# One mixer, its blocks in another order: latents before the second convolution half, head projections between q, k and v, convolution taps spread over the heads

## The edit

The list of blocks is put in another order: u0, cq, ckvg, u1, uq0, q, uq1, ukv0, k, ukv1, v, o and then the gates and outputs as before, where it was u0, u1, ckvg, cq, q, uq0, k, uq1, ukv0, o, ukv1, v. The small parts move with it. The mLSTM heads begin four granules earlier. The taps are handed out at one pair per granule, two at every third, from the third granule of cq on, where they were two per granule. The convolution branch's end moves into gt5 and yc0, and its last step gets a name of its own, `b5`. One activation of a single element is put ahead of ScalarE's first wait for the constants. Waits are changed to suit.

```diff
--- before.py
+++ after.py
@@ -291,23 +291,25 @@
 
         w_in = I["w_in"][0]
         half_w = B_W // 2
-        for j in range(2):
-            blocks[f"u{j}"] = [(st.add([(0, 2, half_w, chunks(w_in, k, 2, Z_UA + j * half_w, half_w)),
-                                        (half_w, 2, half_w, chunks(w_in, k, 2, Z_UG + j * half_w, half_w))], True, BANK), k, 2, BANK)
-                               for k in range(0, DC, 2)]
         N_CKV = C_KVR + C_ROPE
-        blocks["ckvg"] = [(st.add([(0, 2, N_CKV, chunks(w_in, k, 2, Z_CKV, N_CKV)),
-                                   (N_CKV, 2, 4 * A_HEADS, chunks(w_in, k, 2, Z_G, 4 * A_HEADS))], True, N_CKV + 4 * A_HEADS),
-                           k, 2, N_CKV + 4 * A_HEADS) for k in range(0, DC, 2)]
+
+        def dense_pair(name, n, n0, n1, more):
+
+            blocks[name] = [(st.add([(0, 2, n, chunks(w_in, k, 2, n0, n)), (n, 2, more, chunks(w_in, k, 2, n1, more))], True, n + more),
+                             k, 2, n + more) for k in range(0, DC, 2)]
+
+        dense_pair("u0", half_w, Z_UA, Z_UG, half_w)
         dense("cq", w_in, DC, Z_CQ, C_QR)
+        dense_pair("ckvg", N_CKV, Z_CKV, Z_G, 4 * A_HEADS)
+        dense_pair("u1", half_w, Z_UA + half_w, Z_UG + half_w, half_w)
+        dense("uq0", I["w_uq"][0], C_QR // P, 0, 384)
         dense("q", w_in, DC, Z_Q, A_W)
-        dense("uq0", I["w_uq"][0], C_QR // P, 0, 384)
-        dense("k", w_in, DC, Z_K, A_W)
         dense("uq1", I["w_uq"][0], C_QR // P, 384, 384)
         dense("ukv0", I["w_ukv"][0], C_KVR // P, 0, 512)
-        dense("o", w_in, DC, Z_O, A_W)
+        dense("k", w_in, DC, Z_K, A_W)
         dense("ukv1", I["w_ukv"][0], C_KVR // P, 512, 512)
         dense("v", w_in, DC, Z_V, A_W)
+        dense("o", w_in, DC, Z_O, A_W)
         for j in range(6):
             dense(f"gt{j}", w_in, DC, Z_GTS + j * 512, 512)
         for br, w in (("c", I["w_c_out"][0]), ("a", I["w_a_out"][0]), ("b", I["w_b_out"][0])):
@@ -431,55 +433,60 @@
         def put(name, i, what, v=0, off=0, second=False):
             (second_parts if second else first_parts)[at_slot[name, i] + off].append((what, v))
 
-        put("u1", 1, "uturn", 0)
-        put("ckvg", 1, "uturn", 1)
-        put("cq", 0, "gate1")
-        put("cq", 1, "gate1b")
-        put("cq", 1, "krope", second=True)
-        put("cq", 2, "gate2")
-        put("cq", 3, "gate3")
-        put("q", 0, "cnorm", second=True)
-        put("q", 1, "cturn")
-        put("k", 0, "qss", 0, second=True)
+        put("cq", 1, "uturn", 0)
+        put("u1", 0, "cnorm", second=True)
+        put("u1", 1, "gate1")
+        put("u1", 1, "krope", second=True)
+        put("u1", 2, "cturn")
+        put("u1", 3, "gate1b")
+        put("uq0", 1, "uturn", 1)
+        put("q", 0, "gate2")
+        put("q", 0, "qss", 0, second=True)
+        put("q", 2, "gate3")
         put("ukv0", 0, "qss", 1, second=True)
-        put("o", 0, "qrope", second=True)
+        put("k", 0, "qrope", second=True)
         put("v", 0, "kss", second=True)
         put("v", 2, "kmul")
         spacing = (0, 1, 3, 4, 5)
         for w in range(C_HEADS // 2):
             for s, off in enumerate(spacing):
                 put("v", 3, f"c{s + 1}", w, 6 * w + off)
-                if s in (1, 4):
-                    put("v", 3, f"c{s + 1}b", w, 6 * w + off, second=True)
+            put("v", 3, "c2b", w, 6 * w + 1, second=True)
         for h in range(A_HEADS):
             for s, off in enumerate(spacing):
-                put("gt0", 1, f"m{s + 1}", h, 6 * h + off)
-                if s in (0, 3, 4):
-                    put("gt0", 1, f"m{s + 1}b", h, 6 * h + off, second=True)
-        put("yc0", 1, "b1")
-        put("yc0", 1, "b2")
-        put("yc1", 0, "b3")
-        put("yc1", 1, "b4")
+                put("o", 1, f"m{s + 1}", h, 6 * h + off)
+            put("o", 1, "m1b", h, 6 * h, second=True)
+            put("o", 1, "m4b", h, 6 * h + 4, second=True)
+        put("gt5", 1, "b1")
+        put("gt5", 1, "b2")
+        put("gt5", 2, "b3")
+        put("gt5", 3, "b4")
+        put("yc0", 0, "b5")
         put("yb1", 0, "mturn", 0)
         put("out0", 1, "mturn", 1)
 
         LOOK = 4
-        TAPS0, TAPS1, TAPS2 = at_slot["u1", 2], at_slot["ckvg", 2], at_slot["v", 2]
+        HALF0, HALF1 = at_slot["cq", 2], at_slot["q", 0]
         half_taps = [[("conv", (half, tap)) for tap in range(B_TAPS)] for half in range(2)]
+        crowded = {"m2", "qrope", "kss", "kmul", "cturn", "cnorm"}
         steps = []
         for g, (name, i) in enumerate(slots):
             steps.append(("gran", (name, i)))
             if i == len(blocks[name]) - 1:
                 steps.append(("evac", name))
             steps += first_parts[g]
+            taps = []
+            for _ in range(0 if g < HALF0 else 2 if g % 3 == 0 and not crowded & {w for w, _ in first_parts[g] + second_parts[g]} else 1):
+                if half_taps[0] or half_taps[1]:
+                    ahead = g < HALF1 or len(half_taps[0]) >= len(half_taps[1])
+                    taps.append(half_taps[0 if half_taps[0] and ahead else 1].pop(0))
+            turned_last = [(w + "b", v) for w, v in first_parts[g] if w in ("c5", "m5")]
+            if turned_last:
+                steps += taps + turned_last
+                taps = []
             if g + LOOK < n_gran:
                 steps.append(("split", g + LOOK))
-            steps += second_parts[g]
-            crowded = any(what in ("m2", "qrope", "kss", "kmul") for what, _ in first_parts[g] + second_parts[g])
-            for _ in range(0 if g < TAPS0 else 1 if crowded or g < TAPS1 else 2):
-                if half_taps[0] or half_taps[1]:
-                    ahead = g < TAPS1 or len(half_taps[0]) >= len(half_taps[1])
-                    steps.append(half_taps[0 if half_taps[0] and ahead else 1].pop(0))
+            steps += second_parts[g] + taps
         assert not half_taps[0] and not half_taps[1]
 
         parity = {name: i % 2 for i, name in enumerate(order)}
@@ -543,6 +550,8 @@
             act.dma_start(m.rows[:, :], I["v_rows"]).then_inc(rows_in, 16)
             act.dma_start(m.sel[:, :, :], I["c_sel"]).then_inc(rows_in, 16)
             act.dma_start(m.wr[:, :, :], I["w_router"][0].rearrange("(k p) n -> p k n", p=P)).then_inc(m.wr_in, 16)
+            act.wait_ge(pad_ready, 1)
+            act.activation(csm[:, 0, 0, 0:1], upad[:, 0, 0:1], ACT.Copy)
             act.wait_ge(const_in, 32)
             norm_hi_act(act, m, 0, NB4, xhi, col(m, "mix"), xhi_ready, 0, range(0, 2))
             st.split_hi(act, 0)
@@ -684,6 +693,7 @@
                         act.activation(silu[:, c, :], ps[:, (SA, SB)[c // 2], (c % 2) * SEQ:(c % 2 + 1) * SEQ], ACT.Silu,
                                        bias=col(m, "ln_b")[:, c:c + 1],
                                        scale=col(m, "ln_g")[:, c:c + 1]).then_inc(silu_ready, 1)
+                elif what == "b5":
                     act.wait_ge(st.used, last_gran("gt5") + 1)
                     for c in range(4):
                         act.wait_ge(silu_ready, c + 1)
@@ -743,7 +753,7 @@
                     mm.then_inc(irow_ps, 1)
                 elif what == "cturn":
                     pe.wait_ge(cnorm_ready, 2 * T)
-                    pe.wait_ge(upad_ready, 4)
+                    pe.wait_ge(upad_ready, 2)
                     for c in range(5):
                         for t in range(T):
                             src = cq[:, t, c * P:(c + 1) * P] if c < 3 else ckv[:, t, (c - 3) * P:(c - 2) * P]
@@ -751,6 +761,8 @@
                     mm.then_inc(cturn_ps, 1)
                 elif what == "uturn":
                     pe.wait_ge(u_ready, T * (v + 1))
+                    if v == 1:
+                        pe.wait_ge(clo_ready, 5)
                     for c in (2 * v, 2 * v + 1):
                         for t in range(T):
                             mm = pe.transpose(ps[:, (SC, SD)[v], (c % 2) * SEQ + t * P:(c % 2) * SEQ + (t + 1) * P],
@@ -805,7 +817,7 @@
                     if v == 0:
                         pe.wait_ge(qrope_ready, 1)
                         pe.wait_ge(kh_ready, 1)
-                        pe.wait_ge(clo_ready, 5)
+                        pe.wait_ge(upad_ready, 4)
                     else:
                         pe.wait_ge(yclo, v)
                     for j in range(2):
@@ -1113,7 +1125,7 @@
                     for t in range(T):
                         dve.tensor_scalar(u[:, t, :], ps[:, (SA, SB)[t], :], bmv[:, t, 0:1], brstd[:, t:t + 1],
                                           ALU.subtract, ALU.mult).then_inc(bn_ready, 1)
-                elif what == "b4":
+                elif what == "b5":
                     for c in range(4):
                         dve.wait_ge(ybhi, c + 1)
                         dve.tensor_tensor(ylo["b"][:, c, :], silu[:, c, :], yhi["b"][:, c, :].bitcast(F32),
```

## What the kernel has to compute

```python
def _mixer(x, cos, sin, norm_g, w_in, ...):
    xn = _rmsnorm(x, norm_g)
    z = xn @ w_in
    a_q, a_k, a_v, a_o, a_g, b_glu, c_q, c_kv, c_kr, gts = jnp.split(z, IN_OFFSETS, axis=-1)
    # branch a: chunkwise mLSTM, 4 heads of 128, gates from a_g
    h = _rmsnorm(h_fw + h_bw, a_norm_g[:, None, :])
    h = h.transpose(0, 2, 1, 3).reshape(B, S, A_WIDTH) * jax.nn.sigmoid(a_o)
    y_a = h @ w_a_out
    # branch b: gated depthwise convolution, 31 taps over 512 channels
    u_a, u_g = jnp.split(b_glu, 2, axis=-1)
    u = u_a * jax.nn.sigmoid(u_g)
    u = lax.conv_general_dilated(u, conv_w[:, None, :], ..., feature_group_count=B_WIDTH) + conv_b
    y_b = jax.nn.silu(_layernorm(u, conv_ln_g, conv_ln_b)) @ w_b_out
    # branch c: latent attention, 8 heads of 96
    qh = (_rmsnorm(c_q, cq_norm_g) @ w_uq).reshape(B, S, C_HEADS, C_QK_DIM)
    kv = (_rmsnorm(c_kv, ckv_norm_g) @ w_ukv).reshape(B, S, C_HEADS, C_NOPE + C_VDIM)
    ...
    y_c = o.transpose(0, 2, 1, 3).reshape(B, S, C_HEADS * C_VDIM) @ w_c_out
    g = jax.nn.sigmoid(gts).reshape(B, S, N_BRANCHES, D_MODEL)
    return (g[..., 0, :] * y_a + g[..., 1, :] * y_b + g[..., 2, :] * y_c) @ w_out
```

## Where the time went without the edit

| what | before |
|---|---|
| time, median of 3 runs | 1604.17 us (1603.77 to 1605.51) |
| the profiled execution's own time, its span | 1604.28 us, 1602.2 us |
| busy share over the span: PE, PEld, DVE, ACT, POOL | 82%, 53%, 32%, 32%, 14% |
| the mixer | about the first 310 us |
| matmuls of the mixer, L169 to L171 | 272 on each line, 402, 387 and 387 ns |

### Its profile

How to read it: one execution, slowest core, us unless ns; L and a number is a source line. 1 busy time by engine, 2 the same in 40 slices (tenths; PEclk the granted TensorE clock), 3 DMA queues, 4 the chain that set the end, 5 groups by cost and what they waited for, 6 DMA issues and landing times. The chain is left out here.

```text
span 1602.2 us, 17980 instructions
## 1 busy us (share of the span) xinstructions
PE 1314.9 (82%) x7072; PEld 850.1 (53%) x7072; DVE 517.6 (32%) x881; ACT 519.1 (32%) x782; POOL 218.8 (14%) x133
## 2 busy tenths in 40 slices
PE   7898999888666666666666666999999999999998
PEld 6776787642111112222221122577888878778886
DVE  5897558520000000000000000363333445643333
ACT  5564655321000111111100001544444456653442
POOL 0000000000000000000000000273323163223221
PEclk9999999899999999999999889999999999999999
DMA  7464335789999999999999999855565544355550
GB/s 237 131 181 139 107 118 184 303 369 427 427 426 426 426 426 426 426 426 426 426 426 426 426 427 426 310 161 173 181 194 183 184 166 158 106 184 183 183 170 27
DMA packets 122778, 446.73 MB, mean 279 GB/s; under 512 B 8680, under 2 KB 61288, under 8 KB 98160
## 3 DMA queue, kind: packets, MB, share of 16 engines
q1 hardware_dynamic: 121104, 445.29, 72.7%
q10 hardware_dynamic: 1632, 0.88, 0.2%
HBM read 445.10 MB, written 1.05 MB: 278 GB/s over the span
## 5 line engine op out<-in xcount | busy, mean ns | idle before, releaser
L1383 PE MATMUL ps<-sb_e_ring,sb_hT 128*32 128x512 f32 x768 | 198.3, 695 | 70.9 <-DMA sb_e_ring<-w_e_down 70.2
L1368 PE MATMUL ps<-sb_e_ring,sb_consts 128*32 128x384 f32 x1024 | 98.6, 508 | 119.1 <-DMA sb_e_ring<-w_e_up 119.1
L169 PE MATMUL ps<-net_whi,sb_xhi 128*128 128x512 f32 x480 | 190.5, 397 | 4.3 <-DVE sb_xlo L242 3.3
L171 PE MATMUL ps<-net_whi,sb_xlo 128*128 128x512 f32 x480 | 187.8, 391 | 0.0
L170 PE MATMUL ps<-net_wlo,sb_xhi 128*128 128x512 f32 x480 | 187.5, 391 | 0.0
L1383 PEld LDWEIGHTS ps<-sb_e_ring,sb_hT 128*32 128x32 f32 x768 | 50.9, 125 | 206.8 <-issue 198.6
L1310 ACT ACTIVATE sb_xs<-ps 128x512 f32<-128x512 f32 x16 | 9.6, 597 | 457.9 <-PE ps L1383 457.9
L1752 ACT ACTIVATE net_whi<-sb_ring 128x2048 fp32r<-128x2048 f32 x64 | 122.4, 1916 | 64.0 <-PE ps L171 61.8
L1456 DVE TENSOR_TENSOR sb_sg<-ps,sb_sg 128x384 f32<-128x384 f32 x16 | 8.9, 558 | 376.8 <-PE ps L1368 376.8
L1368 PEld LDWEIGHTS ps<-sb_e_ring,sb_consts 128*32 128x32 f32 x1024 | 28.1, 111 | 189.2 <-DMA sb_e_ring<-w_e_up 160.6
L1765 POOL TENSOR_TENSOR net_wlo<-sb_ring,net_whi 128x2048 fp32r<-128x2048 f32 x20 | 92.2, 4610 | 215.4 <-ACT net_whi L1752 215.4
(11 more groups left out here) (349 smaller groups left out, 1986.3 us busy)
## 6 DMA issues: line engine op xcount, KB each, us to landing
sb_ring<-w_e_gate SPq DMA_DIRECT2D x64, 1536.0 KB, 38.4
sb_e_ring<-w_e_up SPq DMA_DIRECT2D x64, 1536.0 KB, 38.9
sb_e_ring<-w_e_down SPq DMA_DIRECT2D x32, 3072.0 KB, 36.7
sb_ring<-ffn_w_gu SPq DMA_DIRECT2D x88, 512.0 KB, 4.6
sb_ring<-ffn_w_down SPq DMA_DIRECT2D x22, 1024.0 KB, 5.0
sb_mix_ring<-w_in SPq DMA_DIRECT2D x40, 512.0 KB, 3.7
sb_ring<-a_w_in SPq DMA_DIRECT2D x8, 1024.0 KB, 14.4
sb_ring<-kv_w SPq DMA_DIRECT2D x8, 1024.0 KB, 5.1
```

Of the source, the lines that this page charges most:

```text
L169: pe.matmul(out, hi, whi, start=start, stop=False)
L171: return pe.matmul(out, lo, whi, start=False, stop=stop)
L1368: mm = pe.matmul(ps[j * CAP:(j + 1) * CAP, GATE if i < 4 else UP, 0:FJ], xgs[:, k, :], place(i)[:, q * E_FF + j * FJ:q * E_FF + (j + 1) * FJ],
L1383: mm = pe.matmul(ps[j * CAP:(j + 1) * CAP, DOWN[h], :], hT[:, b, j * CAP:(j + 1) * CAP], place(i)[:, q, b * D + h * BANK:b * D + (h + 1) * ...
```

## Expected

TensorE was taken to bound the mixer, except where it waits for VectorE. Gains of 13 us idle, 5 clock and 1 start, less 3 of new waits, made 16 us: 1588 us, between 1581 and 1598.

## Timing with the edit

Faster: a run takes 1.1% less time than it did.

| what | before | after |
|---|---|---|
| time, median | 1604.81 us (1603.77 to 1605.51, 4 runs) | 1587.14 us (1586.74 to 1588.84, 4 runs) |
| ratio after to before | | 0.9892, 95% interval 0.9875 to 0.9910 |
| span of the profiled execution | 1602.2 us | 1584.9 us |
| first matmul of the projections starts | 12.41 us | 12.17 us |
| first attention head's turn starts | 130.1 us | 105.3 us |

The account below looks back on a forecast made before the run.

Parts of the forecast that it names:

- TensorE bounds the mixer, except where it waits for VectorE: Mixer, 44 to 136 us: TensorE sets the pace; its idle time of 15.7 us is waiting for VectorE.
- VectorE no longer falls behind, so the head wait should mostly go: First attention head: fewer taps cut VectorE to about 2.3 us per granule, so the 6.4 us wait mostly goes.
- The gate chain gets more granules, so its wait goes too: Gates' cumulative sum: two granules more before TensorE needs it, so the 5.3 us wait goes.
- 13 us of idle time gained, 3 us of new waits: Mixer: 13 us of TensorE's 15.7 us idle time gained, against 3 us of new waits together.
- the forecast one before uq0: Before uq0, which follows the turn of the latents by one granule: a new wait, part of 3 us together.
- The forecast wait at the turn of the convolution's second half: Convolution input's second half, turned right after its sigmoid: a new wait, part of 3 us together.
- The heads, which were to lose time by sharing VectorE with the taps: Attention heads: sharing VectorE with the taps brings new waits, part of 3 us together.
- 5 us of clock: Outer stretches of 44 to 136 us: low clock loses at most 3.5 + 3.1 us; 5 us comes back.
- 1 us at the start: Start-up: the early activation takes the 1.28 us table load out; 1 us gained.
- What follows the mixer begins when it ends: Behind the mixer: the work there begins when the mixer ends, so the 16 us gain reaches the end.
- The rival, heads slowed by taps for about 1609 us: Heads: taps delay each small step by a tap pair, costing more than 20 us; slower by over 0.2%, chance 0.04.

## Looking back

### Why the prediction was right, and which of its terms were off

**Main cause.** The change is faster by 17.7 us (1587.14 against 1604.81 us) because TensorE idles less in the mixer, 7.8 us instead of 20.4 from the first projection to the last matmul, and is busy 4.2 us less for the same matmuls, mostly because a stretch at the low clock is gone (0.67 from 55.2 to 65 us before, behind a wait of 5.3 us; 1.00 after). The idle time had two causes that add up: convolution taps, put at two pairs per granule into VectorE's list, and dependent steps (gates, latents) hung too few granules ahead of TensorE's use of them. Spreading the taps alone gave 8.4 us, lengthening the gate and latent chains alone 4.4 us, and both in the old block order 15.0 us. The new order with two pairs of taps per granule, which there begin eight granules later, gave 13.7 us. The back half of the new order (projections interleaved, heads and the convolution's end earlier) brought nothing that can be seen: with it put back, the kernel took 1587.52 us.

**"TensorE bounds the mixer, except where it waits for VectorE."** Right: in the changed kernel TensorE is busy for 264.3 of the mixer's 272.1 us. At the gates the wait reached further back: VectorE itself stood idle for 2.76 us there until ScalarE had loaded two tables, and with the taps spread alone the gates' wait only fell from 5.3 to 4.5 us.

**"VectorE no longer falls behind, so the head wait should mostly go."** Right in the outcome, 6.4 us to 2.5 us, and shown by its opposite: with the two pairs per granule put back into the changed kernel the wait was 6.4 us again and the time 1590.75 us. The reason was put too strongly. VectorE is still full from 80 to 100 us, 9.97 us in each 10; what changed is that it reaches the sum of the keys' squares 4.4 us instead of 0.5 us before TensorE runs out of matmuls. From that sum to the head's first turn the chain takes 6.96 us either way, 3.03 us of it in GpSimd's power function, and the 2.5 us that are left are what the lead does not cover.

**"The gate chain gets more granules, so its wait goes too."** Right, but the argument lacked a step. With the gates alone moved later in the old order, the wait went and the one for the latents grew from 2.4 to 5.6 us: 1603.06 us, 1.4 us gained of a 5.3 us wait. The gain needed the latents' distance as well, and the lighter VectorE.

**13 us of idle time gained, 3 us of new waits.** Up to the first head the net of 10 us is what was measured: idle time from 44 us to its turn fell from 15.6 to 5.5 us, with one new wait among it, the forecast one before uq0 (2.5 us). The forecast wait at the turn of the convolution's second half did not show. The heads, which were to lose time by sharing VectorE with the taps, gained instead: idle time after the first head's turn fell from 4.4 to 2.1 us. So the idle time gained, apart from the start, was 12.4 us in all, 2.4 us more than forecast, and that 2.4 us came mostly from a place where a cost had been expected.

**5 us of clock.** Measured as 4.2 us less busy time for the same matmuls, about 3.2 us of it, by an estimate from the granted clock, behind the gates' wait, where the clock was 0.67 for 9.8 us and is now 1.00, the full 2.4 GHz. The forecast also counted on the low clock at the first head, and that did not come back: behind a wait of only 2.5 us the next 9.9 us ran at 0.84 as they had behind 6.4 us, with 43 matmuls in either.

**1 us at the start.** This term was wrong. The 1.28 us table load did leave the chain, but ScalarE then waited 1.03 us for the first weights, and the first projection matmul started 0.24 us earlier. The Trainium skill, "ScalarE: Activation LUTs", What ACT_TABLE_LOAD costs, gives about 1283 ns for the load, and the trace agrees with 1.28 us. The drain of about 1380 ns that the page adds to it does not show here: the load starts at 8.00 us and its activation at 9.30 us. The step that failed is that the whole duration was counted, without asking what ScalarE would wait for next.

**"What follows the mixer begins when it ends."** Right, to about 0.5 us: the span shrank by 17.3 us, the mixer by 16.85.

**The rival, heads slowed by taps for about 1609 us.** Refuted by the same 2.1 us of idle time among the heads.

The sum of 16 us came close to the 16.8 us that the traces show partly by luck, because errors cancelled: 2.4 us too little in idle time against 0.8 us too much each at the clock and at the start.

Between the old block order with taps and chains mended and the changed kernel lie 2.7 us by the ratios to before and 2.0 us in the traces, of which 1.5 us is more idle time. The waits at the later heads alone are 1.9 us longer there, so they account for it in size. That the changed place of the heads' last steps on VectorE removes them is likely and not shown.

### What to carry to other kernels

When engines walk one common list, look for filler work on the helper engine ahead of short steps that the main engine waits for, and try to spread the filler first: here it was one line and brought 8.4 of 17.7 us. A wait that is moved away by itself mostly hands its time to the next one in the same queue (5.3 us removed, 1.4 us gained), so lengthen all chains through that queue together. For a wait that remains, compare the chain's length with its lead (6.96 and 4.4 us here): only an earlier start or a shorter chain takes off the rest. And before counting an instruction's removal at its full length, look at what its successor would then wait for.

### What the runs showed of the hardware

An exponential followed by a logarithm of the same 16 columns cost two table loads, as ScalarE's timeline of the kernel before shows, with the rows of VectorE and TensorE that ended their waits:

```profile
46.76 1.28 ACT L625 ACT_TABLE_LOAD   x1
49.44 0.22 ACT L625 ACTIVATE sb_ring<-sb_ring 128x16 f32<-128x16 f32 x1 [1.40 <-DVE sb_ring L964]
49.68 1.28 ACT L627 ACT_TABLE_LOAD   x1
50.97 0.22 ACT L627 ACTIVATE sb_ring<-sb_ring 128x16 f32<-128x16 f32 x1
51.09 2.93 ACT L147 ACTIVATE mix_whi<-sb_mix_ring 128x1024 fp32r<-128x1024 f32 x3
52.17 1.23 DVE L157 TENSOR_TENSOR mix_wlo<-sb_mix_ring,mix_whi 128x1024 fp32r<-128x1024 f32 x1 [2.76 <-ACT mix_whi L147]
55.20 0.98 PE L734 MATMUL ps<-sb_ring,sb_consts 128*128 128x4 f32 x4 [5.32 <-DVE sb_ring L969]
```

From the first load to the end of the logarithm are 4.4 us, for 0.44 us of work: two loads of 1.28 us and 1.40 us of waiting for VectorE. ScalarE does no split in that time. VectorE idled 2.76 us for ScalarE's next high part, up to 52.17 us, and most of that lies within the 5.3 us, up to 55.20 us, in which TensorE stood idle before the gates' cumulative sum. The changed kernel still has both loads (at 44.52 and 50.20 us) and VectorE still idles 2.22 us behind the second. The Trainium skill, "ScalarE: Activation LUTs", Table sets: the hidden batching unit, counts one load for a logarithm and an exponential, since one set holds both; here the rows show two, so for this kernel the measurement decides. The second load ends at 50.96 us and its activation starts at 50.97.

The low clock does not follow from the length of a wait alone. Behind the first head's wait of 2.5 us in the changed kernel the head's eight turns (L826) took 1.92 us and the clock was 0.84 over 9.9 us; behind a wait of 2.6 us at the same place, with the taps spread alone, they took 1.05 us and the clock from 116 to 128 us was 1.00.
